# A two-layer hybrid backbone: the dense products outside the experts take float32 operands as they are

## The chip, the cores and the metric

One core of a Trainium2 chip. The kernel is one program; its time is the device time of one execution in microseconds. Three executions are shown, and one more was profiled.

## What is computed

Two transformer layers over 512 latent and 256 context tokens of width 1024, all in float32. Cut to what matters:

```python
m  = silu(c) @ w_mod[i] + b_mod[i]                 # modulation rows, also for c_ctx; both layers
xn = rmsnorm(h, g1) * (1 + m[1]) + m[0]
# layer 0: xn @ ab_w_in -> z | xBC | dt | q | k | v
#   Mamba-2 SSD both ways on conv(xBC), gated by silu(z), rmsnorm     -> y_ssd
#   2-D neighbourhood attention (all 8 rows x 16 columns) + context   -> o_na
#   h += m[2] * (concat(y_ssd, o_na) @ ab_w_out)
# layer 1: xn @ gqa_w_in -> q | k | v, per-head norm, rotary, 16 query / 4 key heads
#   h += m[2] * (o @ gqa_w_out)
# each layer: h += m[5] * moe(rmsnorm(h, g2) * (1 + m[4]) + m[3])      # 32 experts of 512, top 2 in 1 of 8 groups
out = rmsnorm(h, final_g)
```

The products with w_mod, ab_w_in, ab_w_out, gqa_w_in and gqa_w_out are the dense products outside the experts.

## The kernel before

The program is a row of stages. Each is a block in which every engine has its own instruction list, written by hand; engines meet at its end, and waits inside are on semaphores. The stages stand in this order: constants; modulation; layer 0 (norm, xbc and dt product, convolution, diagonal part of the scan, states, split of the activations, z product, gate, norm, first half of the output projection, q/k/v product, neighbourhood attention, second half of the output projection); experts of layer 0; layer 1 (norm, q/k/v product, rotary, attention, output projection); experts of layer 1; last norm.

**Products.** A `Product` is a list of weight pieces (512 KB, in the modulation 1 MB) and of jobs. A job is one output tile in a bank of PSUM: 128 rows by 512, 256 or 32 columns (2 by 512 in the modulation). For every piece TensorE runs through all jobs of its group, so one output tile is complete with the last piece of the group; two to six groups follow each other over eight banks. `early` issues the first pieces from a stage before; `product_stage` runs the rest. With L.. for lines of the kernel before, its engines do this:

- SyncE (SP) issues `extra` loads (bias or gate rows) and then the pieces into a ring of raw slots (L375); a slot is free when the low part of its piece has been made.
- ScalarE copies a raw piece into a float32r tile, the high part (L472). VectorE subtracts it from the raw piece into a second float32r tile, the low part (L482). Before its first low part VectorE waits for the `extra` loads.
- TensorE makes each product from three float32r matmuls, high x high, high x low and low x high (`split_products`, L1472; the experts use it too).
- ScalarE and VectorE also take the finished tiles out of PSUM (L503, L505, L997; in the output projections L1248 and L1249 with the gate).

The rings are four raw slots and four (modulation three) pairs of parts; the output projections have two raw slots, naqkv three.

**Activations.** These are split too. `norm_stage` writes the high part (L295) and the low part (L304) of each transposed tile, after a plain copy (L291) where one is wanted. Its VectorE does two operations per tile of tokens first (L325, L329), TensorE transposes (L347). Before the z product `split_stage` splits the plain xT again (L979, L985), since the scan had used the space. In `attention_stage` VectorE writes each head's output as high (L1217) and low (L1218). In the same stage SP issues the early pieces of the output projection first, and then the rows of the position bias for each head (L1096).

**Plain float32 matmuls of before.** The experts' down product (L1599), the convolution (L758), the router (L1329) and attention (L1106, L1107, L1128) take float32 operands unsplit.

**Experts** (`experts_stage`): per expert three weight matrices of 2 MB, gate and up split in the same manner (L1609, L1657), down plain; not touched by the change.

Of the kernel before, what the change touches and what calls it, by code (L numbers as in the profile page):

```python
# [170 lines left out]
def modulation_stage(k, load_stream):  # L171

    nc, io = k.nc, k.io
    cond_in, cond_T, silu_ok, hi_ok = k.sem("cond_in"), k.sem("cond_T"), k.sem("cond_silu"), k.sem("cond_high")
# [3 lines left out]
    parts = k.overlay("cond_parts", k.misc_at + 2 * P, 32, F32R)  # L178
    c_hi, c_lo = parts[:, 0:16], parts[:, 16:32]
# [8 lines left out]
    def operands(kk, w):  # L188
        return (c_hi[:, kk:16:8], c_lo[:, kk:16:8]), w
# [14 lines left out]
    product = Product(k, "mod", groups, rings(k, "mod", k.work_at, 4, k.work_at + 8192, 3, 2048), evacuate, load_bias, store)  # L204

    with k.stage() as block:
# [12 lines left out]
        @block.scalar  # L219
        def _(act):  # L220
            act.wait_ge(cond_T, 1)
            act.activation(c_cols, k.ps[:, 7, 0:16], ACT.Silu).then_inc(silu_ok, 1)
            act.wait_ge(silu_ok, 1)
            act.activation(c_hi, c_cols, ACT.Copy).then_inc(hi_ok, 1)

        @block.vector
        def _(dve):
            dve.wait_ge(hi_ok, 1)
            dve.tensor_tensor(c_lo, c_cols, c_hi.bitcast(F32), ALU.subtract)
# [4 lines left out]
def norm_stage(k, src, tiles, g_row, mod, xT, scratch, rows_out=None, out=None, prefetch=None,  # L234
               split=None):
# [12 lines left out]
    hi_ok, lo_ok = k.sem("turned_high"), k.sem("turned_low")  # L248
    turning = xT is not None or split is not None
# [13 lines left out]
    with k.stage() as block:  # L263
# [18 lines left out]
        def _(act):  # L282
# [4 lines left out]
            if turning:  # L287
                for i, t in enumerate(tiles):
                    act.wait_ge(turned, i + 1)
                    if xT is not None:  # L290
                        act.activation(xT[:, :, t * P:(t + 1) * P], turned_ps(i), ACT.Copy).then_inc(copied, 1)  # L291
                    if split:
                        if xT is not None:
                            act.wait_ge(copied, i + 1)
                        act.activation(split[0][:, :, t * P:(t + 1) * P], turned_ps(i), ACT.Copy).then_inc(hi_ok, 1)  # L295

        @block.vector
        def _(dve):
            link = Chain(dve, chain)

            def low(i):
                t = tiles[i]
                dve.wait_ge(hi_ok, i + 1)
                dve.tensor_tensor(split[1][:, :, t * P:(t + 1) * P], turned_ps(i),  # L304
                                  split[0][:, :, t * P:(t + 1) * P].bitcast(F32), ALU.subtract).then_inc(lo_ok, 1)
# [12 lines left out]
            for i, t in enumerate(tiles):  # L318
# [12 lines left out]
                if split and i >= 1:  # L331
                    low(i - 1)
            if split:
                low(T - 1)

        if turning:
            @block.tensor
            def _(pe):
                for i in range(T):
                    pe.wait_ge(rows_ready, i + 1)  # L340
                    if i >= 2:
                        if xT is not None:
                            pe.wait_ge(copied, i - 1)
                        if split:
                            pe.wait_ge(lo_ok, i - 1)
# [6 lines left out]
class Product:  # L352
# [10 lines left out]
    def __init__(self, k, name, groups, ring, evacuate, extra=None, finish=None):  # L363
# [3 lines left out]
        self.w_in = [k.nc.alloc_semaphore(f"{name}_w_in{s}") for s in range(len(ring[0]))]  # L367
        self.loaded = 0

    def slot(self, slots, c):  # L370
        _, kk, n = self.pieces[c][0].shape
        return slots[c % len(slots)][:, 0:kk * n].rearrange("p (k n) -> p k n", k=kk)

    def load(self, sp, c):
        sp.dma_start(self.slot(self.ring[0], c), self.pieces[c][0]).then_inc(self.w_in[c % len(self.w_in)], 16)  # L375

    def early(self, sp):
        for c in range(min(len(self.w_in), len(self.pieces))):
            self.load(sp, c)
            self.loaded += 1  # L380
# [6 lines left out]
def product_stage(p, k, name, w_in, evacuate, extra, finish, prefetch):  # L387
    raw_ring, high_ring, low_ring = p.ring
    groups, pieces, slot = p.groups, p.pieces, p.slot
    R, S = len(raw_ring), len(high_ring)  # L390
    hi_ok, lo_ok, used = k.sem(f"{name}_w_high"), k.sem(f"{name}_w_low"), k.sem(f"{name}_w_used")
    prod = k.sem(f"{name}_prod")
# [16 lines left out]
    def free_slot(eng, c):  # L409

        if c >= S:
            _, _, last, js = runs[c - S]
            if last:
                eng.wait_ge(prod, js[-1] + 1)
            else:
                eng.wait_ge(used, sum(1 for run in runs[:c - S + 1] if not run[2]))

    def split_and_take(which, eng, split):

        link = Chain(eng, chain)  # L420
        for c in range(min(S, len(pieces))):
            split(c)
        for c, _, last, js in runs:
            for j in js:
                if last and jobs[j][2] == which:
                    eng.wait_ge(prod, j + 1)
                    evacuate(which, eng, j, bank(j), link).then_inc(taken[which], 1)
            if c + S < len(pieces):
                split(c + S)

    with k.stage() as block:
# [3 lines left out]
        def _(sp):  # L435
            if extra:
                extra(sp, extra_in)
            for c in range(p.loaded, len(pieces)):
                if c >= R:
                    sp.wait_ge(lo_ok, c - R + 1)  # L440
                p.load(sp, c)
# [9 lines left out]
        def _(pe):  # L451
            for c, first, last, js in runs:
                pe.wait_ge(lo_ok, c + 1)
                hi, lo = slot(high_ring, c), slot(low_ring, c)
                for j in js:
                    if first and j >= 8:
                        pe.wait_ge(taken[jobs[j - 8][2]], order[j - 8])
                    for kk in range(hi.shape[1]):
                        stat, move = jobs[j][1](pieces[c][1] + kk, (hi[:, kk, :], lo[:, kk, :]))
                        mm = split_products(pe, bank(j), stat, move, first and kk == 0,  # L460
                                            last and kk == hi.shape[1] - 1)
# [6 lines left out]
        def _(act):  # L468
            def high(c):
                act.wait_ge(w_in[c % R], 16 * (c // R + 1))  # L470
                free_slot(act, c)
                act.activation(slot(high_ring, c), slot(raw_ring, c), ACT.Copy).then_inc(hi_ok, 1)  # L472
            split_and_take("s", act, high)

        @block.vector
        def _(dve):
            if extra:
                dve.wait_ge(extra_in, extra.count)

            def low(c):  # L480
                dve.wait_ge(hi_ok, c + 1)
                dve.tensor_tensor(slot(low_ring, c), slot(raw_ring, c), slot(high_ring, c).bitcast(F32),  # L482
                                  ALU.subtract).then_inc(lo_ok, 1)
            split_and_take("v", dve, low)

def rings(k, name, raw_at, n_raw, split_at, n_split, size=1024):

    raw = k.overlay(f"{name}_raw", raw_at, n_raw * size)
    parts = k.overlay(f"{name}_parts", split_at, 2 * n_split * size, F32R)
    return ([raw[:, s * size:(s + 1) * size] for s in range(n_raw)],  # L490
            [parts[:, 2 * s * size:(2 * s + 1) * size] for s in range(n_split)],
            [parts[:, (2 * s + 1) * size:(2 * s + 2) * size] for s in range(n_split)])


def split_views(k, name, hi_at, lo_at, n):

    return tuple(k.overlay(f"{name}_{part}", at, KD * n, F32R).rearrange("p (k t) -> p k t", k=KD)
                 for part, at in (("high", hi_at), ("low", lo_at)))
# [1622 lines left out]
```

## Time and profile before

| | before |
|---|---|
| runs shown, us | 3704.09, 3703.32, 3686.86; median 3703.32 |
| profiled execution, us | 3696.23, span 3694.4 |
| PE (TensorE) busy | 3045.5 us, 82% |
| DVE (VectorE) busy | 1706.9 us, 46% |
| ACT (ScalarE) busy | 1334.2 us, 36% |
| POOL busy | 242.8 us, 7% |
| mean granted TensorE clock | 0.864 of 2.4 GHz |
| DMA | 564.31 MB, mean 153 GB/s |

A busy share over the whole span is a mean over stages that are bound by different things. The stages are found by the names of the tiles; the busy time of the engines in a window, and what ended the idle time of an engine just before an instruction, tell what bounds one. PE is a matmul, PEld a weight load, which overlaps matmuls. "issue" is idle time for which the profile shows no cause, PEq is PE's sequencer, and a wait for it mostly means the end of a stage.

### The profile page before, as it was taken

The page shows a single profiled execution, that of the slowest core. Times are in us where ns is not written, and L with a number is a line of the kernel's source. Part 1 is how long each engine was busy: PE and PEld are TensorE (multiplying, and loading weights), DVE is VectorE, ACT ScalarE, POOL GpSimd, SP SyncE. Part 2 cuts the span into 40 slices and gives each one's busy share as a digit, 9 for nine tenths or more (in the row PEclk, how much of TensorE's full clock was granted, in tenths as well). Part 3 has the DMA queues.
Part 4 walks back from the last instruction along what each step waited for, and adds up shares of the span by engine and source line. Part 5 has one row for each costly group of instructions (what it writes and reads, how often), then busy time and mean ns, then how long its engine had stood idle before and what let it go on. Part 6 is the DMA issues. An engine that isn't in the chain of part 4 may idle for free. (4 is left out here: it accounts for less than half of the span.)

```text
span 3694.4 us, 30418 instructions
## 1 busy us (share of the span) xinstructions
PE 3045.5 (82%) x11814; PEld 2044.6 (55%) x11822; DVE 1706.9 (46%) x2036; ACT 1334.2 (36%) x1697; POOL 242.8 (7%) x184
## 2 busy tenths in 40 slices
PE   7788996689978887649999999385998469999993
PEld 2277673578844444546666666173445446666662
DVE  6742636232145454325555545336554345455553
ACT  5521331211133333105545445222442145454542
POOL 0000002100000000011111111000000011111110
PEclk9988758899987777859999999685999589999997
DMA  8910001022110101318888898310001368888893
GB/s 312 329 48 6 1 1 46 17 80 64 40 37 17 19 15 39 126 37 312 310 325 319 312 327 318 145 46 13 1 1 40 123 239 315 324 317 317 315 326 133
DMA packets 295695, 564.31 MB, mean 153 GB/s; under 512 B 64867, under 2 KB 79563, under 8 KB 295499
## 3 DMA queue, kind: packets, MB, share of 16 engines
q1 hardware_dynamic: 276479, 541.31, 41.4%
q0 software_dynamic: 19072, 21.05, 1.6%
q8 instruction: 95, 1.56, 0.2%
q14 instruction: 49, 0.40, 0.0%
HBM read 566.99 MB, written 41.44 MB: 165 GB/s over the span
## 5 line engine op out<-in xcount | busy, mean ns | idle before, releaser
L1657 DVE TENSOR_TENSOR expert_parts<-expert_raw,expert_parts 128x2048 fp32r<-128x2048 f32 x256 | 585.5, 2289 | 634.0 <-ACT expert_parts L1609 633.5
L1472 PE MATMUL ps<-expert_parts,expert_rows_T 128*128 128x512 f32 x3072 | 758.7, 403 | 62.5 <-issue 56.4
L1609 ACT ACTIVATE expert_parts<-expert_raw 128x2048 fp32r<-128x2048 f32 x256 | 488.2, 1910 | 646.4 <-DMA expert_raw<-in_moe_w_gate_dram 509.9
L1472 PEld LDWEIGHTS ps<-expert_parts,expert_rows_T 128*128 128x128 f32 x3072 | 573.5, 190 | 239.8 <-issue 101.4
L1599 PE MATMUL ps<-expert_down,expert_hidden_T 128*128 128x512 f32 x512 | 225.4, 593 | 2.5 <-ACT expert_rows L1620 2.4
L1599 PE MATMUL ps<-expert_raw,expert_hidden_T 128*128 128x512 f32 x512 | 225.0, 592 | 0.0
L1128 PE MATMUL ps<-xt,work 128*128 128x512 f32 x384 | 215.6, 721 | 1.8 <-ACT xt L1170 1.8
L347 PE MATMUL ps<-const,work 128*128 128x128 f32 x224 | 53.6, 420 | 185.0 <-DVE work L329 158.4
L1116 PE MATMUL ps<-const,misc 128*128 128x128 f32 x832 | 144.7, 315 | 59.9 <-ACT xt L1170 59.3
L1494 POOL DMA_INDIRECT pairs<-expert_rows,misc x64 | 118.8, 1856 | 1119.8 <-ACT expert_rows L1620 1119.8
L1116 PEld LDWEIGHTS ps<-const,misc 128*128 128x128 f32 x832 | 111.8, 163 | 123.0 <-issue 104.7
L1106 PE MATMUL ps<-work 64*128 64x512 f32 x256 | 165.6, 731 | 12.7 <-ACT misc L1151 10.3
L1599 PEld LDWEIGHTS ps<-expert_down,expert_hidden_T 128*128 128x128 f32 x512 | 94.8, 190 | 110.5 <-issue 107.6
L1599 PEld LDWEIGHTS ps<-expert_raw,expert_hidden_T 128*128 128x128 f32 x512 | 94.9, 190 | 107.3 <-issue 107.1
L1128 PEld LDWEIGHTS ps<-xt,work 128*128 128x128 f32 x384 | 86.9, 235 | 119.5 <-issue 112.3
L347 PEld LDWEIGHTS ps<-const,work 128*128 128x128 f32 x224 | 43.1, 220 | 196.2 <-DVE work L329 167.8
L1472 PE MATMUL ps<-mod_parts,cond_parts 128*2 128x512 f32 x576 | 136.9, 401 | 17.3 <-DVE mod_parts L482 17.3
L1196 DVE TENSOR_REDUCE misc<-ps 128x1 f32<-128x768 f32 (+1 forms) x96 | 74.6, 777 | 144.4 <-PE ps L1107 144.0
L1170 ACT ACTIVATE xt<-ps 128x768 f32<-128x768 f32 x128 | 102.8, 804 | 83.0 <-PE ps L1116 82.2
L1472 PE MATMUL ps<-x_high,naqkv_parts 128*128 128x256 f32 (+1 forms) x512 | 125.4, 337 | 4.1 <-DVE naqkv_parts L482 4.1
L1561 PE MATMUL ps<-const,expert_rows 128*128 128x128 f32 x512 | 69.1, 279 | 69.7 <-DMA expert_rows<-rows,misc 69.3
L482 DVE TENSOR_TENSOR mod_parts<-mod_raw,mod_parts 128x2048 fp32r<-128x2048 f32 x48 | 109.8, 2292 | 27.8 <-DMA results<-in_b_mod_dram 14.3
(296 smaller groups left out, 4378.6 us busy)
## 6 DMA issues: line engine op xcount, KB each, us to landing
expert_raw<-in_moe_w_gate_dram SPq DMA_DIRECT2D x128, 1024.0 KB, 9.6
expert_raw<-in_moe_w_up_dram SPq DMA_DIRECT2D x128, 1024.0 KB, 14.1
expert_raw<-in_moe_w_down_dram SPq DMA_DIRECT2D x64, 1024.0 KB, 4.8
expert_down<-in_moe_w_down_dram SPq DMA_DIRECT2D x64, 1024.0 KB, 4.8
mod_raw<-in_w_mod_dram SPq DMA_DIRECT2D x48, 1024.0 KB, 5.8
naqkv_raw<-in_ab_w_in_dram SPq DMA_DIRECT2D x24, 512.0 KB, 3.5
work<-pairs SPq DMA_DIRECT2D x20, 512.0 KB, 9.1
work<-mods SPq DMA_DIRECT2D x16, 512.0 KB, 7.0
```

Source lines behind the costliest of these rows:

```text
L347: tr = pe.transpose(k.ps[:, 2 * (i % 2) + kk // 4, (kk % 4) * P:(kk % 4 + 1) * P], xn[:, i % 2, kk * P:(kk + 1) * P], k.ident)
L482: dve.tensor_tensor(slot(low_ring, c), slot(raw_ring, c), slot(high_ring, c).bitcast(F32), ALU.subtract).then_inc(lo_ok, 1)
L1106: pe.matmul(k.ps[:, 2 * (n % 2), :], qT(h, u), kT(h, 0, N_LAT), start=True, stop=True)
L1116: tr = pe.transpose(k.ps[:, 4 + kt // 4, (kt % 4) * P:(kt % 4 + 1) * P], prob_of(n)[:, kt * P:(kt + 1) * P], k.ident)
L1128: mm = pe.matmul(k.ps[:, 6 + i % 2, 0:src.shape[1]], vv(h, kt + (LT if is_ctx else 0)), src, start=(kt == 0), stop=(kt == keys - 1))
L1170: act.activation(dst, src, ACT.Copy).then_inc(pt_ok, 1)
L1196: dve.tensor_reduce(s[:, 1:2], scores_ps(n), AX.X, ALU.max, negate=True).then_inc(mx_done, 1)
L1472: mm = pe.matmul(out, stat[a], move[b], start=(first and i == 0), stop=(last and i == 2))
L1494: return pool.indirect_dma_start(out=k.pairs, out_offset=bass.IndirectOffsetOnAxis(ap=idx[:, 1:2], axis=0), in_=src, in_offset=None, bound ...
L1599: mm = pe.matmul(k.ps[:, 2 + half, :], r["hT"][:, kk, :], r["down"][e % 2][:, kk, c], start=(kk == 0), stop=(kk == DE // P - 1))
L1609: act.activation(piece(r[n + "_hi"], p), piece(r[n], p), ACT.Copy).then_inc(hi_ok[n], 1)
L1657: dve.tensor_tensor(piece(r[n + "_lo"], p), piece(r[n], p), piece(r[n + "_hi"], p).bitcast(F32), ALU.subtract).then_inc(lo_ok[n], 1)
```

## The change

All products made by `Product` take raw float32 pieces and float32 activations. ScalarE's high copies, VectorE's low parts, `split_stage`, and the high and low parts in `norm_stage` and `attention_stage` are gone; three float32r matmuls become one float32 matmul. TensorE waits for the landed piece itself, SP refills a slot when TensorE has used it, and VectorE's wait for `extra` stays. The freed memory becomes longer rings of raw slots, and with them `early` issues more pieces: modulation 10 of 1 MB (4 before), xbc 12 (4), z 6, of which 3 early, from the stage of the states (4, from the split stage), both output projections of layer 0 and that of layer 1 8 (2), naqkv 9 (3), gqkv 12 (4). The experts' products stay split.

The diff, cut to its core:

```diff
@@ modulation_stage
     def operands(kk, w):
-        return (c_hi[:, kk:16:8], c_lo[:, kk:16:8]), w
+        return c_cols[:, kk:16:8], w
...
-    product = Product(k, "mod", groups, rings(k, "mod", k.work_at, 4, k.work_at + 8192, 3, 2048), evacuate, load_bias, store)
+    product = Product(k, "mod", groups, ring(k, ("mod_w", k.work_at, 10), size=2048), evacuate, load_bias, store)
...
@@ norm_stage
-                    if xT is not None:
-                        act.activation(xT[:, :, t * P:(t + 1) * P], turned_ps(i), ACT.Copy).then_inc(copied, 1)
-                    if split:
-                        if xT is not None:
-                            act.wait_ge(copied, i + 1)
-                        act.activation(split[0][:, :, t * P:(t + 1) * P], turned_ps(i), ACT.Copy).then_inc(hi_ok, 1)
+                    act.activation(xT[:, :, t * P:(t + 1) * P], turned_ps(i), ACT.Copy).then_inc(copied, 1)
...
-                if split and i >= 1:
-                    low(i - 1)
-            if split:
-                low(T - 1)
@@ class Product
-    def early(self, sp):
-        for c in range(min(len(self.w_in), len(self.pieces))):
+    def early(self, sp, most=99):
+        for c in range(min(len(self.w_in), len(self.pieces), most)):
             self.load(sp, c)
             self.loaded += 1
@@ product_stage, sync
             for c in range(p.loaded, len(pieces)):
                 if c >= R:
-                    sp.wait_ge(lo_ok, c - R + 1)
+                    _, _, last, js = runs[c - R]
+                    if last:
+                        sp.wait_ge(prod, js[-1] + 1)
+                    else:
+                        sp.wait_ge(used, sum(1 for run in runs[:c - R + 1] if not run[2]))
                 p.load(sp, c)
@@ product_stage, tensor
-                pe.wait_ge(lo_ok, c + 1)
-                hi, lo = slot(high_ring, c), slot(low_ring, c)
+                pe.wait_ge(w_in[c % R], 16 * (c // R + 1))
+                w = p.slot(c)
                 for j in js:
                     if first and j >= 8:
                         pe.wait_ge(taken[jobs[j - 8][2]], order[j - 8])
-                    for kk in range(hi.shape[1]):
-                        stat, move = jobs[j][1](pieces[c][1] + kk, (hi[:, kk, :], lo[:, kk, :]))
-                        mm = split_products(pe, bank(j), stat, move, first and kk == 0,
-                                            last and kk == hi.shape[1] - 1)
+                    for kk in range(w.shape[1]):
+                        stat, move = jobs[j][1](pieces[c][1] + kk, w[:, kk, :])
+                        mm = pe.matmul(bank(j), stat, move, start=(first and kk == 0),
+                                       stop=(last and kk == w.shape[1] - 1))
@@ product_stage, scalar and vector
-            def high(c):
-                act.wait_ge(w_in[c % R], 16 * (c // R + 1))
-                free_slot(act, c)
-                act.activation(slot(high_ring, c), slot(raw_ring, c), ACT.Copy).then_inc(hi_ok, 1)
-            split_and_take("s", act, high)
+            take("s", act)
...
-            def low(c):
-                dve.wait_ge(hi_ok, c + 1)
-                dve.tensor_tensor(slot(low_ring, c), slot(raw_ring, c), slot(high_ring, c).bitcast(F32),
-                                  ALU.subtract).then_inc(lo_ok, 1)
-            split_and_take("v", dve, low)
+            take("v", dve)
@@ new
+def ring(k, *homes, size=1024):
+
+    slots = []
+    for name, at, n in homes:
+        whole = k.overlay(name, at, n * size)
+        slots += [whole[:, s * size:(s + 1) * size] for s in range(n)]
+    return slots
@@ attention_stage, vector
-                hi, lo = [x[r:r + HD, h // 2, a:b].rearrange("p (u t) -> p u t", t=P) for x in oT]
-                link(dve.tensor_copy(hi, src))
-                dve.tensor_tensor(lo, src, hi.bitcast(F32), ALU.subtract).then_inc(o_ok, 1)
+                dve.tensor_copy(oT[r:r + HD, h // 2, a:b].rearrange("p (u t) -> p u t", t=P), src).then_inc(o_ok, 1)
@@ layer_even
-    ssd_states_stage(k, v)
-    x = split_views(k, "x", R2, k.big_at, TOK)
-    z = gate_projection(k, v, x)
-    split_stage(k, k.xT, x, z.early)
+    z = gate_projection(k, v, k.xT)
+    ssd_states_stage(k, v, lambda sp: z.early(sp, 3))
     z.run()
...
-         "ring": rings(k, "naqkv", W + 18432, 3, R3, 3)}
+         "ring": ring(k, ("naqkv_w", W + 18432, 3), ("naqkv_w2", R2, 6))}
```

## Rows read from the trace of the kernel before

**Rows 1.** Part 1 of the page: busy us, share of the span, instructions.
```profile
PE   3045.5 (82%) x11814; PEld 2044.6 (55%) x11822; DVE 1706.9 (46%) x2036; ACT 1334.2 (36%) x1697; POOL 242.8 (7%) x184
```
**Rows 2.** Windows: from:to, length, busy of PE, PEld, DVE, ACT, POOL; clock; DMA; GB/s.
```profile
26.10:163.00 136.90, 136.88 (x576) 48.51 (x576) 119.86 (x70) 86.32 (x45) 0.00 (x0) 1.00 0.99 361
212.00:315.20 103.20, 103.20 (x576) 90.76 (x577) 21.89 (x24) 14.21 (x22) 0.00 (x0) 0.97 0.15 43
315.20:341.00 25.80, 25.80 (x146) 25.80 (x145) 0.57 (x3) 0.78 (x3) 0.00 (x0) 0.60 0.00 1
630.30:699.50 69.20, 69.16 (x288) 55.48 (x288) 8.29 (x7) 13.45 (x18) 0.00 (x0) 0.97 0.09 31
745.70:813.40 67.70, 67.70 (x288) 55.66 (x288) 22.48 (x29) 6.36 (x6) 0.00 (x0) 0.96 0.21 70
817.70:1019.00 201.30, 201.28 (x1056) 172.56 (x1056) 43.08 (x45) 31.00 (x43) 0.00 (x0) 0.99 0.19 55
1467.50:1536.00 68.50, 68.50 (x288) 55.34 (x288) 22.73 (x29) 6.36 (x6) 0.00 (x0) 0.98 0.14 47
2422.40:2500.60 78.20, 78.20 (x336) 64.43 (x336) 17.79 (x18) 13.36 (x16) 0.00 (x0) 0.97 0.16 54
2831.60:2877.40 45.80, 45.78 (x192) 37.52 (x192) 17.38 (x21) 6.36 (x6) 0.00 (x0) 0.95 0.21 69
1060.00:1400.00 340.00, 291.81 (x818) 154.08 (x818) 176.39 (x507) 128.30 (x337) 0.00 (x0) 0.77 0.10 18
2550.00:2820.00 270.00, 245.42 (x832) 128.13 (x833) 126.54 (x224) 112.41 (x194) 0.00 (x0) 0.92 0.01 4
```
**Rows 3.** Timeline of PE and PEld: start us, us, engine, line, operation, records.
```profile
1904.21 7.03 PE L1599 MATMUL ps<-expert_raw,expert_hidden_T 128*128 128x512 f32 x16
393.85 1.95 PEld L758 LDWEIGHTS ps<-work 128*128 128x128 f32 x9 [0.24 <-issue]
1581.51 20.69 PE L1329 MATMUL ps<-work,xt 128*128 128x32 f32 x96 [3.73 <-DMA work<-in_router_w_dram]
```
**Rows 4.** Timeline: SP's issues and the modulation's start; last, the experts' preload.
```profile
7.42 2.34 SPq L375 DMA_DIRECT2D mod_raw<-in_w_mod_dram  x4
...
10.15 1.47 SPq L185 DMA_DIRECT2D results<-in_b_mod_dram  x2
12.56 1.91 ACT L472 ACTIVATE mod_parts<-mod_raw 128x2048 fp32r<-128x2048 f32 x1 [3.29 <-DMA mod_raw<-in_w_mod_dram]
...
26.12 4.42 PE L1472 MATMUL ps<-mod_parts,cond_parts 128*2 128x512 f32 x10 [17.32 <-DVE mod_parts L482]
...
1542.48 5.33 SPq L1458 DMA_DIRECT2D expert_raw<-in_moe_w_up_dram  x2
```
**Rows 5.** Timeline of the first norm of layer 0, VectorE and PE.
```profile
182.10 1.28 DVE L325 SCALAR_TENSOR_TENSOR work<-stream,misc,work 128x1024 f32<-128x1024 f32 x1
...
184.57 1.28 DVE L325 SCALAR_TENSOR_TENSOR work<-stream,misc,work 128x1024 f32<-128x1024 f32 x1
...
187.16 1.97 PE L347 MATMUL ps<-const,work 128*128 128x128 f32 x8 [0.48 <-DVE work L329]
...
208.11 1.22 DVE L304 TENSOR_TENSOR xbc_x_low<-ps,xbc_x_high 128x1024 fp32r<-128x1024 f32 x1 [2.36 <-ACT xbc_x_high L295]
```
**Rows 6.** Timeline: the split stage's first issue; the scan's norm, PE's first transposes.
```profile
619.11 12.71 SPq L375 DMA_DIRECT2D z_raw<-in_ab_w_in_dram  x6
...
721.30 3.67 PE L347 MATMUL ps<-const,work 128*128 128x128 f32 x16 [21.57 <-DVE work L325]
```
**Rows 7.** Groups of PE's instructions: busy us, mean ns, then idle before them.
```profile
L1472 PE MATMUL ps<-about_na_parts,na_o_high 128*128 128x512 f32 x192 | 61.5, 402 | 7.5 <-DVE about_na_parts L482 7.5
...
L1472 PE MATMUL ps<-gqaout_parts,gqa_o_high 128*128 128x512 f32 x128 | 41.2, 404 | 6.5 <-DVE gqaout_parts L482 6.5
```
**Rows 8.** Timeline of VectorE in neighbourhood attention: first bias rows; one low part.
```profile
1029.48 1.09 DVE L1183 TENSOR_TENSOR work<-work,const 128x896 f32<-128x896 f32 x1 [10.88 <-DMA work<-rpb_flat]
...
1218.77 0.68 DVE L1218 TENSOR_TENSOR na_o_low<-ps,na_o_high 64x512 fp32r<-64x512 f32 x1
```

## What I expected, and how I worked it out

> **What bounds the kernel now.** I read the page first: TensorE (PE) is busy for 3045.5 of 3694.4 us [rows 1]. But PE, VectorE and DMA take turns, so I asked for busy time by stage. In every dense product outside the experts PE is busy for the whole window, at a granted clock of 0.95 to 1.00 (the narrow dt product: 0.60), that is 2.4 GHz but for the first microseconds [rows 2]. The splitting done by ScalarE and VectorE lies beside it, except at a stage's start. So these stages are worth what PE's work is worth, plus their starts. The modulation stage is as full for PE, and also moves 361 GB/s [rows 2]. The two expert stages, half of the span, are not touched; I cost them at nothing, as nothing they wait for is edited.
>
> **Counting the products.** One contraction step (128 rows of weights against up to 512 columns) is now three split matmuls. Steps of 512 columns: modulation 192, xbc 96, z 96, about_ssd 96, naqkv 224, about_na 96, gqkv 112, gqaout 64, together 976. Steps of 256 columns: xbc 96, naqkv 128. Steps of 32 (dt): 48. By their windows a 512 step costs about 0.69 us now (z: 69.2 us less about 2 of cold start, over 96, is 0.70; about_ssd 0.68; modulation 134.9/192 = 0.70) [rows 2]. The x288 and x576 counts are three records per step.
>
> **What a plain step costs.** The experts' down product is plain float32 already: 8 steps of 512 columns show as 16 records, two per step, in 7.03 us. The last record lasts 0.59, so starts are (7.03 - 0.59)/15 = 0.429 us apart and a step costs 0.86 us. For narrow steps the convolution has plain matmuls of 260 columns: nine weight loads in 1.95 us, the last 0.19, are 0.22 us apart. Scaled to 256 columns a step is 0.434 us, against about 0.36 split. The router is the dt product's twin, 48 steps of 32 columns, and takes 20.69 us [rows 3].
>
> Adding some 2 us of cold start to each stage, as now, PE time changes as follows. Modulation: 192 x 0.86 + 2 = 167.1 against 136.9, +30.2. xbc: 82.6 + 41.7 + 2.5 = 126.8 against 103.2, +23.6. dt: 20.7 against 25.8, -5.1. z: 84.6 against 69.2, +15.4. about_ssd: 84.6 against 67.7, +16.9. naqkv: 192.6 + 55.6 + 1 = 249.2 against 201.3, +47.9 (the largest term). about_na: 84.6 against 68.5, +16.1. gqkv: 98.3 against 78.2, +20.1. gqaout: 57.0 against 45.8, +11.2 [rows 2, 3]. Sum +176.3 us. It is all on the path, since PE has no idle time in these windows.
>
> Bounds of the step: 0.853 if only columns counted (4 x 512 at 2.4 GHz) and 0.90 if these stages add what split matmuls add over their 213 ns (about 16 ns a record); that is -7 to +40 us. I take 0.86, measured on the same operands' kind.
>
> The split records come 0.69/3 = 0.23 us apart, so two plain records are 3.7 of them. The Trainium skill (FP8 and Floating Point Precision, TensorE Precision Notes) says that true FP32 takes four passes through the array. Four passes at the split pace would be 0.92 us a step, and the whole kernel some 3870 us; the row on the down product gives 0.86 and decides for me, though it leaves that page's count standing.
>
> **What goes at the starts.** A plain product waits for a landed piece only, no longer for a high copy (about 1 us, half of the 1.91 for 2048 columns) and a low one (1.22) [rows 4, 5].
> xbc: the norm's VectorE loop runs from 182.10 and ends its last low part at 209.33 (208.11 + 1.22), and PE starts at 212.00 [rows 2, 5]. Without low parts a tile costs 2.5, as the first one does (182.10 to 184.57), so the six are ready at 197.1; transposes (1.97) and copy (about 1) end near 200.3; PE starts near 200.7. -11.3 us [rows 5].
> gqkv: the same stage with one ScalarE copy fewer in it now, which shortens the tail there by about 1 and the first tiles as well: -8.6, an estimate.
> z: the split stage disappears. It begins at 619.11 and PE starts at 630.30 [rows 2, 6]; z's three pieces now land during the states stage. -11.0.
> about_ssd: its norm also loses the low parts; it becomes bound by PE's transposes (16 in 3.67 us, say 1.9 a tile) and ends near 721.3 + 6 x 1.9 + 1 = 733.8 [rows 6]. VectorE no longer has to have the gate rows and a low part before PE can begin, so PE starts near 734.2 instead of 745.70 [rows 2]: -11.5. The gate rows now queue behind eight weight pieces, but these have landed by then, and the first evacuation is 40 us away.
> about_na: PE waited 7.5 us, of which 1 stays (stage change): -6.5. gqaout: 6.5 us, of which 1.3 stay for the last copy and the stage change, -5.2 [rows 7]. naqkv: -2.3.
> Modulation: nothing, by an argument that needs the queue. Now four pieces are issued in 2.34 us, the next stage's first issue comes at 10.15, 0.4 us after them, and the first piece has landed at 12.56; yet PE starts at 26.12, since VectorE waits for the bias rows [rows 4]. That wait goes. But the stage before it now issues ten pieces of 1 MB, and a stage ends only when its engines, SyncE (SP) too, are done. In the experts' preload two such issues held SP for 5.33 us, 2.7 each, which is the pace of the data (361 GB/s make 2.9), where earlier ones take 0.6 (2.34 us for four) [rows 2, 4]. I read from this that about 4 MB can be outstanding. So SP gets rid of the tenth piece when about six have landed, near 12.6 + 5 x 2.7 = 26.1 us. The gain of 12.5 us is given back: 0, with 0 to -12.6 as bounds.
> Sum of the starts: -56.4 us.
>
> **What is moved past a queue.** In the neighbourhood attention SP issues the early weight pieces ahead of the bias rows: two of 0.5 MB now, eight after. VectorE waits 10.88 us there for the bias rows of head 0 and all engines behind it [rows 8]. Six more pieces are 3.1 MB, at the 361 GB/s of the modulation 8.7 us; that window holds a slow start, so I take 8.3 [rows 2]: +8.3, bounds 0 and +12. In the other stages the early pieces come after what the stage itself waits for.
>
> **Attention loops.** Each head's output loses a low part: 0.68 us for 512 columns (32 in all) [rows 8], and some 0.4 for the 256 context ones (16). It stands ahead of the next row maximum on VectorE, which the exponential and then PE wait for. At full price that is 18 us in the neighbourhood loop and 11 in the other; at the least nothing. PE is busy for 292 of 340 us and 245 of 270 [rows 2], so part is covered: I take half, -9 and -5. SP's refill waits change to ones on PE with rings of 6 to 12 slots, far from binding (a piece lasts PE 3.4 us or more and lands every 2.7 at most).
>
> **The sum.** 176.3 - 56.4 + 8.3 - 14 = +114.2 us. The profiled execution took 3696.2 us (span 3694.4), the median of the others is 3703.3; so 3810.
>
> **The rivals.**
> 1. Starts win more than thought: SP is not held at the modulation stage. PE then starts at about 13.8. For: the first piece lands at 12.56. Against: the row of 5.33 us. 3810 - 12.6 = 3798. Chance 0.12.
> 2. The clock. The neighbourhood loop is granted 0.77 (a good part at 1.2 GHz), the other 0.92, with smaller gaps [rows 2]. Shorter gaps on VectorE could lift the first toward the second: PE's 292 us there would shrink by a sixth, 48 us, if all of it ran at 0.92; with the other engines' shares of each cycle I put it at 30 us beyond my 9. 3780. Against: 0.7 us per head closes few gaps. Chance 0.05. The Trainium skill (TensorE: Matmul & The Clock Gate, HAM oscillation) says that idle gaps between bursts of matmuls bring the half clock back; these two rows agree in direction.
> 3. Four passes at today's pace, 0.92 us a step: 0.06 x 976 + 0.03 x 224 = +65, hence 3875. Against: the down product's 0.429 a record. Chance 0.04.
> 4. Weight loads (0.19 us each) that don't hide behind plain matmuls: 2 x 0.1 us a step or more, +220, 4030. Against: the convolution's records have one load each and still come 0.22 apart [rows 3]. Chance 0.03.
> 5. Not slower: a plain step takes its two records at the split pace, 0.23 us each, because the down rows are slow for a reason of their own (the experts' transfers, say). Then 0.46 a step: -0.23 x 976 - 0.12 x 224 - 67 (dt, starts, bias rows, attention) = about -318, 3378. It decides as soon as a step costs less than about 0.75 us. Against: the convolution's 260 columns at 0.22 happen without that traffic. Chance 0.04. That the edit leaves the products in split type would land there too; its tiles are declared float32.
>
> **How the numbers follow.** The forecast itself 0.72, for 3790 to 3830 with its bounds; with rivals 1 and 2, 0.89. The range 3776 to 3846 takes these in, the +40 of the step's upper bound in part, and the spread of the runs shown (17 us). A change of 0.5% is about what a measurement of this kernel can tell from none. Slower 0.95; faster 0.04; within 0.5% 0.01.
>
> **What would show it.** In the profile after: two records per step, 0.43 us apart; z's window near 84 us and naqkv's near 249; xbc's product beginning some 11 us sooner after its norm; no split stage; PE's first modulation record near 26 us (or 14: rival 1), and the stretch of that product 167 us; VectorE waiting about 19 us for the bias rows; experts unchanged. The prediction is wrong if records are closer than 0.4 us, or if the expert stages move.

## The result, and the profile after

| | before | after |
|---|---|---|
| median of four runs, us | 3698.62 (3686.86 to 3704.09) | 3793.05 (3789.37 to 3805.72) |
| ratio, 95% interval | | 1.0266 [1.0229, 1.0303] |
| profiled execution, us | 3696.23, span 3694.4 | 3805.72, span 3803.9 |

The kernel is slower by 94 us in the medians and by 109.5 us from profile to profile; the profiled execution after was the longest of its four. All working below goes from span to span.

Part 1 of the page of the changed kernel (it answers to [rows 1]):

```profile
PE 3215.8 (85%) x10574; PEld 1872.4 (49%) x10574; DVE 1448.4 (38%) x1836; ACT 1149.0 (30%) x1557; POOL 243.4 (6%) x184
```

VectorE lost 258 us of work and ScalarE 185, TensorE gained 170, and the kernel became slower: the work taken away lay beside TensorE's, and the work added was on the path.

The windows of the changed kernel, product by product in the order of [rows 2] (modulation, xbc, dt, z, about_ssd, naqkv, about_na, gqkv, gqaout), then the two attention loops; columns as there:

```profile
26.00:192.50 166.50, 166.50 (x384) 32.66 (x384) 15.59 (x23) 0.00 (x0) 0.00 (x0) 1.00 0.84 283
230.00:355.90 125.90, 125.90 (x386) 73.83 (x386) 8.31 (x12) 4.24 (x11) 0.00 (x0) 0.98 0.01 1
355.90:372.40 16.50, 16.47 (x97) 16.34 (x95) 0.57 (x3) 0.78 (x3) 0.00 (x0) 0.63 0.00 1
652.20:737.90 85.70, 85.11 (x192) 37.27 (x192) 0.00 (x0) 8.33 (x13) 0.00 (x0) 0.97 0.10 31
768.87:851.40 82.53, 82.53 (x192) 36.36 (x192) 15.23 (x22) 0.00 (x0) 0.00 (x0) 1.00 0.21 70
853.20:1100.90 247.70, 247.62 (x704) 133.68 (x704) 15.22 (x22) 9.13 (x21) 0.00 (x0) 1.00 0.12 32
1551.50:1635.80 84.30, 84.15 (x192) 37.05 (x192) 15.21 (x22) 0.00 (x0) 0.00 (x0) 0.98 0.04 13
2514.10:2612.10 98.00, 98.00 (x224) 43.09 (x224) 4.84 (x7) 3.58 (x6) 0.00 (x0) 0.98 0.00 0
2934.50:2989.70 55.20, 55.17 (x128) 24.23 (x128) 9.68 (x14) 0.00 (x0) 0.00 (x0) 1.00 0.03 10
1143.00:1483.00 340.00, 292.67 (x820) 153.35 (x818) 157.79 (x471) 124.99 (x333) 0.00 (x0) 0.77 0.09 17
2702.00:2932.00 230.00, 211.43 (x748) 109.54 (x747) 102.75 (x186) 99.16 (x173) 0.00 (x0) 0.98 0.00 1
```

PE is as full as before, VectorE and ScalarE are next to idle beside it, and each contraction step shows as two records (x192 for 96 steps). The last line must not be held against the last of [rows 2]: that one starts earlier in its stage, with a clock of 0.62 from 2550 to 2594 us. The stretch of the kernel before that answers to it, with nearly as many matmuls, is this one, and its clock is 0.98 too:

```profile
2594.00:2825.00 231.00, 209.69 (x741) 108.53 (x739) 110.07 (x195) 97.07 (x170) 0.00 (x0) 0.98 0.00 1
```

With the starts and ends of these windows and those of [rows 2], the whole span splits into products and what lies between them:

| stretch, us | before | after | change | forecast |
|---|---|---|---|---|
| modulation | 136.9 | 166.5 | +29.6 | +30.2 |
| xbc | 103.2 | 125.9 | +22.7 | +23.6 |
| dt | 25.8 | 16.5 | -9.3 | -5.1 |
| z | 69.2 | 85.7 | +16.5 | +15.4 |
| about_ssd | 67.7 | 82.5 | +14.8 | +16.9 |
| naqkv | 201.3 | 247.7 | +46.4 | +47.9 |
| about_na | 68.5 | 84.3 | +15.8 | +16.1 |
| gqkv | 78.2 | 98.0 | +19.8 | +20.1 |
| gqaout | 45.8 | 55.2 | +9.4 | +11.2 |
| to the modulation's start | 26.1 | 26.0 | -0.1 | 0 |
| modulation to xbc | 49.0 | 37.5 | -11.5 | -11.3 |
| dt to z | 289.3 | 279.8 | -9.5 | -11.0 |
| z to about_ssd | 46.2 | 31.0 | -15.2 | -11.5 |
| about_ssd to naqkv | 4.3 | 1.8 | -2.5 | -2.3 |
| naqkv to about_na | 448.5 | 450.6 | +2.1 | -7.2 |
| about_na to gqkv | 886.4 | 878.3 | -8.1 | -8.6 |
| gqkv to gqaout | 331.0 | 322.4 | -8.6 | -10.2 |
| gqaout to the end | 817.0 | 814.2 | -2.8 | 0 |
| sum | | | +109.5 | +114.2 |

The window of z after runs 0.6 us past z's last matmul (PE is busy for 85.11 of 85.70 us): read by the matmuls, z is +15.9 and the stretch behind it -14.6. The expert stages, which no edit touches, moved little: of the 8.1 us between about_na and gqkv, the norm ahead of gqkv gave 9.8 (from the start of its loop on VectorE to the start of the product 27.1 us in the kernel before and 17.3 in the changed one), and the rest, most of it experts, took 1.7 longer.

Two readings in the table needed more than a window. First the start. The timeline of the changed kernel, SP's issues and TensorE's first modulation records (start us, us, engine, line, operation, count, idle before and what ended it; it answers to [rows 4]):

```profile
7.57 17.96 SPq L346 DMA_DIRECT2D mod_w<-in_w_mod_dram  x10
25.93 2.29 SPq L183 DMA_DIRECT2D results<-in_b_mod_dram  x2
25.98 4.31 PE L419 MATMUL ps<-mod_w,misc 128*2 128x512 f32 x6 [16.84 <-PEq L132]
```

Ten issues hold SP for 17.96 us, where four took 2.34. The next stage begins at 25.9 for all engines, and PE had waited 16.84 us for nothing but that (PEq). Second, neighbourhood attention (NA) and the two output projections behind attention (timeline of SP, VectorE, then PE; they answer to [rows 7, 8]):

```profile
1101.92 4.16 SPq L346 DMA_DIRECT2D about_na_w<-in_ab_w_out_dram  x8
...
1118.67 1.09 DVE L1111 TENSOR_TENSOR work<-work,const 128x896 f32<-128x896 f32 x1 [18.62 <-DMA work<-rpb_flat]
...
1551.65 1.19 PE L419 MATMUL ps<-about_na_w,results 128*128 128x512 f32 x1 [0.78 <-PEq L132]
...
2934.52 1.96 PE L419 MATMUL ps<-gqaout_w,work 128*128 128x512 f32 x4 [1.05 <-PEq L132]
```

VectorE waits 18.62 us for the first bias rows instead of 10.88: +7.7. The idle time ahead of about_na is 0.78 instead of 7.5, ahead of gqaout 1.05 instead of 6.5.

### The profile page after: what moved, and what is told of

Same layout as the page of the kernel before. It is cut to its first block and busy times, and to the rows that moved or that the text cites. A ratio compares the mean times of both kernels' runs of the same rounds, so it can differ in the third digit from the quotient of the medians.

```text
span 3803.9 us, 27471 instructions
## 1 busy us (share of the span) xinstructions
PE 3215.8 (85%) x10574; PEld 1872.4 (49%) x10574; DVE 1448.4 (38%) x1836; ACT 1149.0 (30%) x1557; POOL 243.4 (6%) x184
## 5 line engine op out<-in xcount | busy, mean ns | idle before, releaser
L1583 DVE TENSOR_TENSOR expert_parts<-expert_raw,expert_parts 128x2048 fp32r<-128x2048 f32 x256 | 585.7, 2290 | 630.3 <-ACT expert_parts L1535 630.1
L1034 PE MATMUL ps<-work 64*128 64x512 f32 x256 | 166.0, 732 | 19.8 <-ACT misc L1079 17.5
L419 PE MATMUL ps<-mod_w,misc 128*2 128x512 f32 x384 | 166.5, 596 | 16.8 <-PEq L132 16.8
L419 PE MATMUL ps<-xt,naqkv_w 128*128 128x256 f32 (+1 forms) x512 | 165.4, 486 | 1.8 <-PEq L132 1.8
L448 ACT ACTIVATE work<-ps 128x256 f32<-128x256 f32 (+1 forms) x34 | 14.4, 422 | 445.6 <-PE ps L419 445.6
L274 ACT ACTIVATE work<-stream 128x1024 f32<-128x1024 f32 x26 | 27.5, 1056 | 361.6 <-PEq L132 361.0
L419 PEld LDWEIGHTS ps<-xt,naqkv_w 128*128 128x128 f32 x512 | 97.2, 190 | 70.4 <-issue 63.8
## 6 DMA issues: line engine op xcount, KB each, us to landing
expert_raw<-in_moe_w_up_dram SPq DMA_DIRECT2D x128, 1024.0 KB, 14.3
```

Of the source, the lines that this page charges most:

```text
L419: mm = pe.matmul(bank(j), stat, move, start=(first and kk == 0), stop=(last and kk == w.shape[1] - 1))
L1034: pe.matmul(k.ps[:, 2 * (n % 2), :], qT(h, u), kT(h, 0, N_LAT), start=True, stop=True)
L1583: dve.tensor_tensor(piece(r[n + "_lo"], p), piece(r[n], p), piece(r[n + "_hi"], p).bitcast(F32), ALU.subtract).then_inc(lo_ok[n], 1)
```

## The experiments

From the shortest to the longest execution of one kernel there are 6 to 23 us. Where a version ran once (experiments 2, 3 and 4) it has no interval, and the verdict rests on the stretch that the edit touches. The kernel before, run beside experiments 1 and 2 and the versions with one and three operations of experiment 4, had a median of 3697.98 us (3693.9 to 3706.35, 7 runs); beside the others it had 3697.68 us over nine runs.

**1. Is it SP's queue that gives the modulation's start back?** The changed kernel with four early pieces in the modulation, and in NA the bias rows of two heads ahead of the early pieces.

```diff
-            product.early(sp)
+            product.early(sp, 4)
@@ attention_stage, sync
-            prefetch(sp)
+            if bias is None:
+                prefetch(sp)
             if bias is not None:
                 for h in range(HEADS):
+                    if h == 2:
+                        prefetch(sp)
```

> The changed kernel with two orders of issue mended: the stage ahead of the modulation product issues 4 of its 10 early pieces (the rest follow in the product's own stage), and in neighbourhood attention the bias rows of heads 0 and 1 are issued ahead of the eight early weight pieces. Theory (SP is held by a queue that takes some 4 MB, and a stage ends with SP): PE's first modulation matmul moves from 25.98 to about 13.8 us and VectorE's wait for the first bias rows falls from 18.62 to about 8 us, so 22 us less than the changed kernel, near 3771 against its median of 3793. Rival (the start is held by something else, such as the landing of data or the bias rows of the modulation): the start stays at 26 and only the 10 us of attention go, near 3783.

Measured: 3778.79 us median, ratio to the kernel before 1.0202 [1.0171, 1.0232], span 3783.3. Timeline of this kernel, SP, PE and VectorE:

```profile
7.37 2.38 SPq L346 DMA_DIRECT2D mod_w<-in_w_mod_dram  x4
10.14 1.72 SPq L183 DMA_DIRECT2D results<-in_b_mod_dram  x2
11.91 19.55 SPq L346 DMA_DIRECT2D mod_w<-in_w_mod_dram  x7
...
12.85 17.32 PE L419 MATMUL ps<-mod_w,misc 128*2 128x512 f32 x36 [4.17 <-DMA mod_w<-in_w_mod_dram]
...
1096.69 1.09 DVE L1114 TENSOR_TENSOR work<-work,const 128x896 f32<-128x896 f32 x1 [9.21 <-DMA work<-rpb_flat]
```

PE starts 13.1 us sooner, at the landing of the first piece, and its product is no longer for it (12.8 to 179.2 is 166.4 us). The bias wait halves (-9.4). The span fell by 20.6, near the 22 expected; the median fell by only 14.3 (from 3793.05), and both profiled executions are the longest of their kernel's four. So both losses came from the issues' place and number, not from the arithmetic. The next seven issues still take SP 19.55 us, but now inside the product, where nothing waits behind them.

**2. One product alone.** The kernel before, with only xbc and dt plain: the plain `Product` of the changed kernel and its ring of 12 slots, the norm's split parts still made.

```diff
-    v["ring"] = rings(k, "xbc", rest_at, 4, rest_at + 4096, 4)
+    v["ring"] = ring(k, ("xbc_w", rest_at, 12))
...
-    return Product(k, "xbc", groups, v["ring"], ...
+    return PlainProduct(k, "xbc", groups, v["ring"], ...
...
-    xbc = ssd_projection(k, v, x)
+    xbc = ssd_projection(k, v, k.xT)
```

> The kernel before with the xbc and dt product alone made plain (12 raw slots, as in the change); its norm still makes the high and low parts, which nobody reads. Theory (PE's work decides and a plain step is 0.86 us against 0.69 split): the xbc stretch goes from 103.2 to 126 us, dt from 25.8 to 16.5, PE starts 2 us sooner after the norm, and nothing else moves: +11 us in all, near 3707 by the profile's 3696. Rival (plain steps cost less outside the whole change, or the gain of the start comes from the plain product and not from the norm): total change 0 or below.

Measured: 3705.55 us, span 3703.8 (+9.4). Windows of xbc and dt in it:

```profile
210.30:336.70 126.40, 126.40 (x384) 73.95 (x385) 8.30 (x12) 4.23 (x11) 0.00 (x0) 0.98 0.01 1
336.70:352.70 16.00, 16.00 (x97) 15.88 (x96) 0.57 (x3) 0.78 (x3) 0.00 (x0) 0.66 0.01 1
```

xbc +23.2, dt -9.8, start -1.7; the z product begins at 641.3 instead of 630.3, +11.0, and that is kept to the end within the variation (the median of the kernel before is 7.6 us below this one run). Xbc's price is there with neither the other stages' changes nor the norm's, so it is the matmuls'. The eight extra early pieces did nothing for a product in which PE never waited.

**3. Do the products follow TensorE's work and nothing else?** The kernel before without the third split matmul (low part of the weights or activations times the high part is left out; splits, loads and waits stay).

```diff
-                        mm = split_products(pe, bank(j), stat, move, first and kk == 0,
-                                            last and kk == hi.shape[1] - 1)
+                        pe.matmul(bank(j), stat[0], move[0], start=(first and kk == 0), stop=False)
+                        mm = pe.matmul(bank(j), stat[0], move[1], start=False,
+                                       stop=(last and kk == hi.shape[1] - 1))
```

> The kernel before with two of the three split terms in every dense product outside the experts: the low part of one operand times the high part of the other is left out (part of the computation is missing). Splitting, loads, waits and evacuations are as before, so only TensorE's matmuls fall by a third. Theory (these stages outside modulation last as long as TensorE's records): z through gqaout fall by about a third, 0.23 us for each of some 780 512-column steps and 0.12 us for each of some 220 256-column ones, together about -207 us; modulation falls only to what splitting or loading allows, about -9. Total about 3480 us. Rival (the stages are held by splitting, loads or evacuations, and TensorE's time is only filled up to them): under 60 us of gain, 3640 or more.

Measured: 3481.74 us, span 3480.0 (-214.4). Windows of its modulation, its naqkv and its NA loop:

```profile
26.50:157.80 131.30, 99.51 (x384) 29.07 (x384) 119.12 (x70) 86.16 (x45) 0.00 (x0) 0.99 1.02 375
727.60:861.50 133.90, 133.90 (x704) 115.25 (x704) 42.16 (x45) 30.97 (x43) 0.00 (x0) 0.99 0.30 83
894.00:1274.00 380.00, 327.70 (x900) 171.57 (x901) 191.94 (x552) 139.82 (x368) 0.00 (x0) 0.76 0.09 16
```

Naqkv fell from 201.3 to 133.9 us, a third, and stayed full; the eight products outside the modulation gave 218 us; what lies between the products took some 9 us longer, in stages whose code is unchanged. So splitting was hidden in them down to two thirds of their length, and removing it could earn nothing there but the starts. The modulation gave only 5.6 of 136.9: PE is then busy for 99.5 of 131.3 us, and the DMA share is 1.02 at 375 GB/s. ScalarE's copies now wait 37.0 us in all for pieces to land (from 30 to 155 us); in the kernel before they waited for TensorE. So the modulation had been held by PE with about 6 us to spare over the transfers, and not the 9 expected.

**4. What an operation on VectorE costs in the attention loops.** The changed kernel with one, two and three subtractions behind each copy of a head's output, as the low part stood before; their results go nowhere. The edit for one:

```diff
-                dve.tensor_copy(oT[r:r + HD, h // 2, a:b].rearrange("p (u t) -> p u t", t=P), src).then_inc(o_ok, 1)
+                dst = oT[r:r + HD, h // 2, a:b].rearrange("p (u t) -> p u t", t=P)
+                junk = k.negb[r:r + HD, 0:b - a].rearrange("p (u t) -> p u t", t=P)
+                link(dve.tensor_copy(dst, src))
+                dve.tensor_tensor(junk, src, dst, ALU.subtract).then_inc(o_ok, 1)
```

With one:

> The changed kernel, with VectorE again making a low part of each head's output in both attention loops (into memory that nobody reads; the output is the same). My prediction's theory (half of each low part is on the path): the neighbourhood loop, 432 us from the first masked bias to the last head's copy, grows by 9 us, the other loop, 268 us, by 5. Rival (the loops have slack for it, since the neighbourhood loop of the changed kernel is no shorter than that of before): both within 1.5 us.

With three:

> As attn_low1 with three such operations one after the other per head's output (2.1 us of VectorE for 512 columns). Theory of half price: +27 and +16 us. Rival of full slack: within 2 us still. If there is slack of about one operation: nothing with one, and most of two operations' price with three, +20 and +11.

With two, run after these:

> The changed kernel with two subtractions behind each copy of an attention result (the changed kernel has none, the runs before this had one and three). Their results go nowhere. Theory (VectorE is late in a step of the loop, TensorE goes idle, and the granted clock drops to its lower level once it is idle enough): between one operation (GQA loop +3 us, clock near 0.98) and three (+69 us, clock 0.83) lies a step and not a line, so two give under 15 us in the GQA loop if the clock stays above 0.95, and over 40 if it is under 0.9. Rival (each operation simply lengthens the loop by its own time): +3, +36, +69, that is +33 to +36 at two, with the clock half way at about 0.9. NA loop: 0 to +5 us in both.

Measured from the start of a product's last record to the next product's first:

| operations added | span | naqkv to about_na | gqkv to gqaout | clock, grouped-query loop |
|---|---|---|---|---|
| none | 3803.9 | 451.2 | 322.9 | 0.98 |
| one | 3812.2 | +0.4 | +3.6 | 0.98 |
| two | 3845.0 | +0.7 | +46.5 | 0.86 |
| three | 3882.6 | +10.6 | +71.6 | 0.83 |

Neither half price nor slack of one operation fits both loops. NA took one and two operations for nothing and three for 10.6 us; GQA paid 3.6 for one and, for three, far more than the 16 or 11 expected.

Window of the grouped-query (GQA) loop with one operation added:

```profile
2710.00:2940.00 230.00, 208.33 (x732) 107.52 (x731) 109.39 (x195) 95.70 (x167) 0.00 (x0) 0.98 0.00 1
```

With two, the loop and then three stretches of 40 us out of it:

```profile
2698.00:2974.00 276.00, 243.16 (x746) 120.97 (x744) 121.77 (x215) 98.77 (x170) 0.00 (x0) 0.86 0.00 1
...
2806.00:2846.00 40.00, 35.99 (x110) 17.77 (x109) 17.04 (x30) 13.88 (x24) 0.00 (x0) 0.83 0.00 1
2846.00:2886.00 40.00, 35.34 (x132) 18.41 (x130) 22.13 (x40) 17.00 (x29) 0.00 (x0) 1.00 0.00 1
2886.00:2926.00 40.00, 35.46 (x104) 17.70 (x104) 17.58 (x32) 14.42 (x27) 0.00 (x0) 0.83 0.00 0
```

With three:

```profile
2707.00:3007.00 300.00, 257.32 (x750) 125.82 (x749) 132.51 (x231) 100.04 (x173) 0.00 (x0) 0.83 0.00 0
```

Some 750 matmuls take 211.4 us with none (the window of the changed kernel above), 243.2 with two, 257.3 with three: of the growth of the loop from 230 to 276 us, PE's own records are 32 and idle time only 14. The clock is not half way: stretches of the loop stand at 1.00 or at 0.83 to 0.87. So the second operation cost 43 us for 11 us of VectorE's time (16 operations of 0.69), mostly through the clock. PE's idle time in the loop is 18.6 us with none, 21.7 with one and 32.8 with two. The Trainium skill (TensorE: Matmul & The Clock Gate, HAM oscillation) says that idle gaps between bursts of matmuls bring the half clock back; over the whole loop the trace agrees in direction. Stretch by stretch it isn't shown: PE is idle for 4.0 us in a stretch at 0.83 and for 4.7 in the one at 1.00.

For the change itself the row of one operation counts: taking the low parts out gave about 3 us in GQA and nothing that can be read in NA. The waits of VectorE show where the freed time went in NA (what it waited for, us in all, times, longest; 400 us of the loop before, from 1060, and after, from 1143):

```profile
DVE misc L1189 <- PE ps L1107: 173.6, 44, 7.9
...
DVE misc L1117 <- PE ps L1035: 185.0, 44, 7.9
```

TensorE runs 958 matmuls in the first stretch and 957 in the second, so the pace is the same. VectorE is busy for 202.7 and 184.0 us, 18.7 less. All its waits for TensorE together came to 190.6 and then 202.5 us, 11.9 more: most of what the low parts left free became waiting, on an engine that waits for TensorE up to 7.9 us at a time in both kernels. With one, two and three operations put back these waits are 183, 167 and 151 us, and the matmuls 957, 957 and 936. Why GQA, where VectorE waits too (some 106 us of 231 before, 114 of 230 after), pays for one operation and NA, whose clock is 0.77 in both kernels, for none isn't shown.

**5. The queue positions in the kernel before.** The kernel before with two waits moved: VectorE's wait for `extra` stands ahead of its first evacuation, and NA's bias rows of two heads are issued ahead of the early pieces (as in experiment 1).

```diff
@@ product_stage, vector
-            if extra:
-                dve.wait_ge(extra_in, extra.count)
@@ split_and_take
                 if last and jobs[j][2] == which:
+                    if not waited:
+                        eng.wait_ge(extra_in, extra.count)
+                        waited = True
                     eng.wait_ge(prod, j + 1)
```

> The kernel before with two waits moved and nothing else: VectorE's wait for the rows that a stage loads extra now stands ahead of its first evacuation and not ahead of its first split, and in the NA attention stage the bias rows of heads 0 and 1 are issued ahead of the early weight pieces. Theory (the starts are set by these rows in the queue, whatever the arithmetic): modulation starts about 9 us earlier, about_ssd 4, about_na 4, gqaout 2.5, and the NA loop begins about 3 us earlier; the rest is unchanged. Total about -22, 3676 us. Rival (another wait, the first split pieces or the transposes of the norm, ends at the same time): within 5 us of the kernel before.

Measured: 3677.62 us median (3674.36 to 3680.25), ratio 0.9946 [0.9929, 0.9964], span 3672.6. Timeline of this kernel, PE and then VectorE:

```profile
16.78 12.68 PE L1476 MATMUL ps<-mod_parts,cond_parts 128*2 128x512 f32 x48 [7.96 <-DVE mod_parts L483]
...
1016.84 1.09 DVE L1187 TENSOR_TENSOR work<-work,const 128x896 f32<-128x896 f32 x1 [8.86 <-DMA work<-rpb_flat]
```

The modulation starts at 16.8 instead of 26.1 (-9.3), z to about_ssd gave 4.0, naqkv to about_na 10.9, gqkv to gqaout 3.8. The last two are more than the 7 and 2.5 expected, but the NA stretch, with its code unchanged, took 448.5 us in the kernel before, 455 in experiment 2 and 453 in experiment 3, so 4 us there can't be read. That variation goes with the granted clock: 400 us of the NA loop, where TensorE has the same work, in experiment 2, the kernel before and this one:

```profile
1072.00:1472.00 400.00, 343.07 (x942) 180.94 (x941) 200.41 (x579) 146.90 (x385) 0.00 (x0) 0.75 0.08 15
...
1060.00:1460.00 400.00, 342.37 (x958) 180.47 (x957) 202.71 (x582) 147.62 (x387) 0.00 (x0) 0.77 0.08 15
...
1041.00:1441.00 400.00, 343.33 (x970) 180.34 (x968) 202.70 (x582) 148.29 (x390) 0.00 (x0) 0.78 0.08 15
```

The whole is 0.5% faster, and the interval leaves 1 out.

**6. The best of both.** As 5, and the dt product alone plain; every split is still made.

```diff
+                    if name == "xbc" and jobs[j][0][1] == 32:
+                        raw = slot(raw_ring, c)
+                        t = j - js[0]
+                        for kk in range(KD):
+                            mm = pe.matmul(bank(j), k.xT[:, kk, t * P:(t + 1) * P], raw[:, kk, :],
+                                           start=(kk == 0), stop=(kk == KD - 1))
+                        mm.then_inc(prod, 1)
+                        continue
```

> As the run with the late waits, and the dt product alone goes plain: its operands are the unsplit activations and the unsplit weight slot, all its splits still being made. Theory: dt falls from 25.8 us to about 16.5 (-9), as it did in the changed kernel and where xbc and dt alone were changed; with the moved waits about -31, 3668 us, under both kernels. Rival (dt's gain needs the plain xbc ahead of it, which leaves TensorE's queue further ahead): dt gives nothing, 3676 us.

Measured: 3664.95 us median of five (3660.57 to 3667.98), ratio 0.9912 [0.9897, 0.9926], span 3658.8. Window of its dt product:

```profile
307.10:323.30 16.20, 16.20 (x98) 16.18 (x97) 0.57 (x3) 0.78 (x3) 0.00 (x0) 0.65 0.01 1
```

Dt takes 16.2 us instead of 25.8 (27.3 in experiment 5), also behind a split xbc. From xbc's last record to z's first it is 8 us less than in experiment 5; the medians differ by 12.7, and the 5 us left lie in stages that the edit doesn't touch. This version is 33 us (0.9%) faster than the kernel before, run beside it, and 128 us below the changed kernel's median, which was taken at another time.

## Why the prediction came out as it did

The time (3793.05; forecast 3810, from 3776 to 3846) and the sign were as forecast. By its steps:

- **A plain step of 0.86 us against 0.69.** Right. About_ssd runs its 96 steps in 82.53 us at full clock, 0.860 each; the modulation, with two columns of weights, 166.5/192 = 0.867. Experiment 2 shows the price alone, and experiment 3 that these stages follow TensorE's work. The Trainium skill (FP8 and Floating Point Precision, TensorE Precision Notes) says that true FP32 takes four passes. An estimate by that rule, four times 512 columns at 2.4 GHz, is 0.853 us, and the trace agrees with its 0.860. Four passes at the split pace (rival 3, 0.92) are not what the windows show. The products came to +165.7 instead of +176.3. Of the 10.6 too much, 4.2 are dt's (next point) and 3.9 the cold start I gave to about_ssd and gqaout as "now". Their windows stood at clock 0.96 and 0.95 behind 9.0 and 6.5 us of idle time on TensorE; behind 1.4 and 1.1 us they stand at 1.00. That the shorter idle time is the cause is argued: about_na, whose idle time went from 7.5 to 0.8, is at 0.98 in both kernels, behind a loop at 0.77.
- **dt, -5.1.** Mis-sized: -9.3. The router is its twin in shape, but ran wholly at 1.2 GHz (granted 0.50 from 1581.5 to 1602.2 us), while dt follows a full product, and its window shows 0.63.
- **Modulation start, 0.** Right, and by its mechanism: SP held, 25.98 against 26.1. Experiment 1 shows the 13 us that were given back, rival 1's price, once SP isn't held.
- **Starts of xbc, gqkv, z, naqkv.** Right within 1.5 us each; gqkv's was an estimate without a working.
- **about_ssd's start, -11.5.** Mis-sized: -14.6, or -15.2 by the table. I took its transposes at 1.9 us a tile, as they were when cold; they now take 4.84 us for 24, three tiles, and 1.09 for the last eight.
- **Bias rows, +8.3.** Right: +7.7, undone by experiment 1.
- **Attention loops, -9 and -5.** The step that failed, in NA. I took half of the full price of 18 us, on the ground that the low part stands ahead of the next row maximum; in NA it was nothing, since VectorE waited for TensorE there before and only waited longer after. The stretch naqkv to about_na came to +2.1: bias +7.7, start -6.7, low parts about 0, and the rest is variation. Experiment 4 puts an operation back for +0.4 and two for +0.7. Kernels with the same code there differ by up to 7 us, so a price of a few us can't be excluded; half price for two, 18, can. In GQA the idle time ahead of gqaout gave 5.4 and the loop about 3.
- **Rivals.** No clock rise in NA (0.77 and 0.77; rival 2). The 0.92 that I set beside it for the other loop was a mean over the stage's beginning at 0.62 and a loop already at 0.98. Weight loads stay hidden (rival 4): the full windows hold 0.860 to 0.89 us a step, cold starts counted in, and not 1.06. Two records at 0.23 us (rival 5) would have given 3378; they come 0.43 apart.

The products were forecast 10.6 us too dear and what lies between them 5.9 too cheap; that leaves the 4.7 us by which the sum missed the profile. That these misses have opposite signs is luck: NA alone was 9.3 off, dt 4.2 and about_ssd's start 3 to 4 the other way. The profiled execution itself was 12.7 over its median, and these two make the 17 us between 3810 and 3793.

## What to carry to other kernels

Before trading an engine's preparation for fewer but costlier matmuls, ask which engine is full in that very stage. Here three split matmuls of 0.23 us are cheaper than one plain of 0.86 wherever TensorE is full, and only the 32-column product was worth making plain. Some of the earlier starts were to be had without the change, by moving waits and issues: 20 us in experiment 5, of which 9 at the modulation, whose start the change had left where it was. What the norms gave the change without their low parts (11.5 us at xbc, 8.1 at gqkv), and the split stage, was not tried on the split kernel. A longer list of prefetches lengthens the stage that issues it and everything queued behind it. When you count what an operation costs in a loop with little slack, add one and then two: the first may be nearly free and the second cost the clock.

## What the runs showed that I had not expected

- The grouped-query loop stands next to a cliff: one more operation on VectorE per head's output costs 3.6 us, two cost 46.5, with the granted clock from 0.98 to 0.86 (one execution each).
- A 2-column weight tile takes TensorE as long as one of 128: 0.43 us a record of 512 columns in both.
- The neighbourhood attention stretch varies by some 7 us between kernels whose code is the same there (448.5 to 455), with the granted clock: 942 matmuls in 400 us at 0.75, 958 at 0.77, 970 at 0.78. No run here tells what sets the clock there.
